# A fused hybrid layer on eight cores: projections into banks given by name, and three gated sums moved from VectorE to GpSimd

**Trace summary.** The page is one execution under the profiler, slowest core; times in us unless marked ns, Lnnn a source line. Parts: engine busy times, 40 slices in busy tenths (PEclk is TensorE's granted clock), DMA queues, the critical chain, the costliest instruction groups (busy, mean ns, idle before and its releaser), DMA issues.

```text
span 754.6 us, 9536 instructions; the slowest of 8 cores (744.5 to 754.6 us)
## 1 busy us (share of the span) xinstructions
PE 631.0 (84%) x3100; PEld 281.6 (37%) x3100; DVE 470.5 (62%) x550; ACT 409.8 (54%) x505; POOL 144.4 (19%) x178
## 2 busy tenths in 40 slices
PE   0458659968759979999977989999699999999993
PEld 0122224436314324444433434446244444344441
DVE  1257977687994547959979769920233256789313
ACT  1547785679752558756595684223122267766212
POOL 2001001010100100221133300211001026975300
PEclk9997886867657869999999999999889999999997
DMA  8997517391693515793333344899517765999932
GB/s 188 226 245 164 87 29 112 57 144 25 142 217 143 88 24 85 112 155 68 57 56 56 56 70 77 187 164 167 91 16 115 122 99 92 205 189 171 169 54 111
DMA packets 23190, 87.45 MB, mean 116 GB/s; under 512 B 2789, under 2 KB 3045, under 8 KB 22120
## 3 DMA queue, kind: packets, MB, share of 16 engines
q0 software_dynamic: 18720, 63.58, 52.8%
q1 hardware_dynamic: 4424, 23.27, 9.7%
HBM read 144.11 MB, written 6.30 MB: 199 GB/s over the span
## 4 chain that ended last, share of the span: by engine, by line
PE 51%; DVE 19%; ACT 12%; issue 10%; DMA 6%; DVEq 0%; SPq 0%; POOL 0%; ACTq 0%; POOLq 0%
PE psum_all L746 11%; PE psum_all L795 10%; PE psum_all L891 5%; PE psum_all L543 5%; PE psum_all L678 3%; PE psum_all L877 3%; DVE ft_p L1654 3%; DVE ft L1593 3%; DMA sb_wring<-win 3%; PE psum_all L733 2%; DMA x<-xs 2%; PE psum_all L508 2%; DVE ft_p L1657 2%; PE psum_all L854 2%; PE psum_all L531 2%
## 5 line engine op out<-in xcount | busy, mean ns | idle before, releaser
L746 PE MATMUL psum_all<-h,sb_wring 128*128 128x512 bf16 x768 | 176.5, 387 | 15.4 <-DVE ft L1596 9.8
L746 PEld LDWEIGHTS psum_all<-h,sb_wring 128*128 128x128 bf16 x768 | 75.3, 99 | 113.5 <-issue 32.6
L1593 DVE SCALAR_TENSOR_TENSOR ft<-psum_all,sb_pp,ft 128x1008 f32<-128x1008 f32 x48 | 60.5, 1261 | 29.3 <-ACT ft L1210 29.2
L1210 ACT ACTIVATE ft<-psum_all,sb_pp 128x1024 f32<-128x1024 f32 x48 | 57.3, 1199 | 35.1 <-PE psum_all L746 34.8
L1596 DVE SCALAR_TENSOR_TENSOR ft<-psum_all,sb_pp,ft 128x1008 f32<-128x1008 f32 x48 | 60.8, 1267 | 5.0
L795 PE MATMUL psum_all<-hid,sb_wring 128*128 128x512 bf16 x264 | 59.5, 382 | 0.8 <-DVE hid L1583 0.8
L459 PE MATMUL psum_all<-sb_csil,sb_wring 128*128 128x2 bf16 x384 | 11.8, 164 | 41.0 <-DMA sb_wring<-wada 20.4
L1654 DVE SCALAR_TENSOR_TENSOR ft_p<-psum_all,sb_pp,ft_p 128x510 f32<-128x510 f32 x48 | 35.7, 743 | 16.2 <-ACT ft_p L1271 16.2
L354 POOL DMA_DIRECT2D sb_wring<-wup x36 | 20.0, 558 | 129.7 <-PE psum_all L678 55.8
L877 PE MATMUL psum_all<-h_p,sb_wring 128*128 128x512 bf16 x192 | 42.6, 379 | 1.4 <-DVE ft_p L1657 1.4
L877 PE MATMUL psum_all<-h_p,wring 128*128 128x512 bf16 x192 | 42.2, 379 | 1.6 <-DVE ft_p L1657 1.6
(11 more groups left out here) (191 smaller groups left out, 1074.0 us busy)
## 6 DMA issues: line engine op xcount, KB each, us to landing
sb_wring<-wup POOLq DMA_DIRECT2D x36, 512.0 KB, 7.7
sb_wring<-wada POOLq DMA_DIRECT2D x24, 512.0 KB, 13.7
x<-xs SPq DMA_DIRECT2D x4, 2048.0 KB, 17.5
sb_wring<-wdn POOLq DMA_DIRECT2D x20, 384.0 KB, 13.0
sb_wring<-win POOLq DMA_DIRECT2D x13, 512.0 KB, 6.9
wring<-wup POOLq DMA_DIRECT2D x12, 512.0 KB, 10.0
wring<-wdn POOLq DMA_DIRECT2D x12, 384.0 KB, 15.4
xres<-xs SPq DMA_DIRECT2D x4, 1024.0 KB, 18.0
```

What stands on the lines that cost most here:

```text
L746: ins = pe.matmul(ps[:, b + t, :], lhsT=wcol(s, k, h), rhs=h2[:, k, cols(t)], start=k == 0, stop=k == 7)
L1210: act.activation(out=ft[:, o, h, :], in_=wide(b), func=AF.Identity, bias=pp[:, pcols("fb", fc)], scale=pp[:, pcols("fw", 48 + fc)]).then_i ...
L1593: dve.scalar_tensor_tensor(out=sv[:, :, 1:64], in0=pv[:, :, 0:63], scalar=pp[:, pcols("fw", fc)], in1=sv[:, :, 1:64], op0=ALU.mult, op1=AL ...
```

**Timings so far.**

| | before |
|---|---|
| time, median of 3 runs (lowest to highest) | 753.23 us (751.57 to 753.35) |
| the profiled execution: its time / span of its slowest core | 756.21 us / 754.6 us |
| spans of the 8 cores | 744.5 to 754.6 us |
| busy share of the span: TensorE, VectorE, ScalarE, GpSimd | 84%, 62%, 54%, 19% |
| mean granted TensorE clock of the cores | 0.893 to 0.934 of full speed |

**Task.**

```python
h = rms_norm(x, norm1) * (1 + sc1) + sh1                # sc1, sh1 ... = split(silu(c) @ w_ada + b_ada)
xr, yr, u, v = jnp.split(h @ w_in, 4)                   # 512 channels each
xc = dw_conv(xr, w, b, left=2)                          # 4 taps
r, i = sigmoid(xc @ w_a + b_a), sigmoid(xc @ w_x + b_x) # heads of 64 channels
a = exp(-8 * r * softplus(-lam))
b = sqrt(1 - a * a) * (i * xc)
hf, hb = scan(a, b, forward), scan(a, b, backward)      # each direction with its own gates
o_lru = gelu(yr) * (hf + hb)
o_sgu = gelu(u) * (sgu_ws @ gelu(v) + sgu_bs)           # within chunks of 128 positions
x = x + g1 * (concat(rms_norm(o_lru), rms_norm(o_sgu)) @ w_out)
# then norm2, a gated feed-forward part with a convolution of 3 taps, a residual, and a last norm
```

**Patch.**

- The banks of the projections `xr`, `y`, `u` and `v` are given by a table. The first two `y` projections and the second `u` and third `v` (`u` 1, `v` 2) now go to the pairs of the gates (G and H), and the modulation vectors go to G.
- The order of work follows on TensorE and ScalarE: `y` 0 and 1 stand ahead of the first gates of block 1, and ScalarE takes them before it empties the last `xr` projection; each `mods` comes later. VectorE no longer takes `mods(1)` ahead of its first scan.
- The weights of `win` 2 and 3 come ahead of four modulation weights, and the other loads follow suit.
- The gated sum of blocks 0, 1 and 2, `gelu(y) * (hf + hb)`, two operations on 128x1024 float32, runs on GpSimd, between its weight loads; that of block 3 stays on VectorE. Those who wait for the sums wait for GpSimd's signals.

The diff (`A, B, G, H` are the pairs that begin at banks 0, 2, 4 and 6; left out are the removal of `rot` and the same replacement of bank numbers in other helpers):

```diff
@@ -42,13 +42,17 @@
 ON_POOL = (3, 5, 7, 9, 11, 13, 15, 17)
 W = 1024
 
-SGU0 = 0
-
-MODBANK = {1: 2, 2: 2, 3: 0}
+MODG = 4
+
+A, B, G, H = 0, 2, 4, 6
+PBANK = {("xr", 2, "hi"): A, ("xr", 2, "lo"): B, ("xr", 3, "hi"): A, ("xr", 3, "lo"): B, ("y", 0): G, ("y", 1): H, ("y", 2): A,
+         ("y", 3): B, ("u", 0): A, ("u", 1): H, ("u", 2): B, ("u", 3): A, ("v", 2): H, ("v", 3): B, ("v", 0): A, ("v", 1): B}
 
 SQDVE = 2
 NSLOT, NSLOT2 = 6, 12
 MODB = 7
+
+GPOOL = 3
 
 MODS = [(0, 8), (8, 12), (12, 16), (16, 20), (20, 24)]
...
@@ -255,6 +260,14 @@
     def shid(j):
 
         return (g_shid if j in ON_POOL else s_hid).at(j)
+
+    def hs(c):
+
+        return (g_hs if c < GPOOL else v_hs).at(c)
+
+    def gated_sum(c):
+
+        return (g_ol if c < GPOOL else v_ol).at(c)
 
 
     freed = {}
@@ -311,8 +324,8 @@
 
 
 
-    wseq = [wada_d[u] for u in range(8)] + [win_d[0], win_d[1]] + [wada_d[u] for u in range(8, 12)]
-    wseq += [win_d[2], win_d[3], win_d[4]] + [wada_d[u] for u in range(12, 16)] + [win_d[5], win_d[6], win_d[7]]
+    wseq = [wada_d[u] for u in range(8)] + [win_d[0], win_d[1], win_d[2], win_d[3]] + [wada_d[u] for u in range(8, 12)]
+    wseq += [win_d[4], win_d[5]] + [wada_d[u] for u in range(12, 16)] + [win_d[6], win_d[7]]
     wseq += [wada_d[u] for u in range(16, 20)] + [wout_d[m] for m in range(4)]
     wseq_up = [wup_d[j] for j in range(NUP)]
     wseq += wseq_up[0:4] + [wada_d[u] for u in range(20, 24)] + wseq_up[4:6] + [win_d[0]] + wseq_up[6:7] + [win_d[1]] + wseq_up[7:]
@@ -358,6 +371,15 @@
             ring.taken += n
             load(ahead)
 
+        def gated(c):
+
+            f, b = unit(c, 1)[:, 1, :], unit(c, 2)[:, 1, :]
+            pool.wait_ge(*v_lru.at((c, 2, "h")))
+            pool.tensor_tensor(out=b, in0=f, in1=b, op=ALU.add).then_inc(*g_hs.up(c))
+            pool.wait_ge(*g_hs.at(c))
+            pool.wait_ge(*a_gelu.at(("y", c)))
+            pool.tensor_tensor(out=ol[:, c, :], in0=ol[:, c, :], in1=b, op=ALU.mult).then_inc(*g_ol.up(c))
+
         load(6)
         for u in range(8):
             use(1, min(5, 8 - u))
@@ -366,13 +388,16 @@
         use(1, 3)
         pool.dma_start(out=wsT[:].rearrange("p a b -> p (a b)"), in_=ws_d).then_inc(*sgu_in.up("ws", 16))
         load(5)
-        use(1)
+        use(3)
+        gated(0)
         for u in range(4):
             use(1)
-        use(3, 4)
+        use(2, 6)
+        gated(1)
         for u in range(4):
             use(1)
-        use(3, 4)
+        use(2, 4)
+        gated(2)
         for u in range(4):
             use(1)
         use(4, 4)
...
@@ -511,16 +529,15 @@
                 release(li, p_xr, (m, t))
 
         def xr2(m, half):
-            b = rot()
+            b = PBANK["xr", m, "hi" if half else "lo"]
             xr(m, 2 * half + 1, b + 1)
             xr(m, 2 * half, b)
 
         def mods(i):
 
-            b = rot()
-            bank(b, (v_mod, (i, 1)))
+            bank(MODG, (v_mod, (i, 1)))
             for u in range(*MODS[i]):
-                mod(u, b)
+                mod(u, MODG)
 
         def gate(c, u):
             src, d = UNITS[u]
@@ -536,7 +553,7 @@
             if m % 2 == 0:
                 held[name] = take()
             li, s = held[name]
-            b = rot()
+            b = PBANK[name, m]
             bank2(b, (a_gelu, (name, m)))
             for t in (1, 0):
                 for k in range(8):
...
@@ -625,37 +642,36 @@
         xr(1, 1, 1)
         xr(0, 0, 2)
         xr(1, 0, 0)
-        nslot[0] = 1
         xr2(2, 1)
         gate(0, 1)
         xr2(2, 0)
         gate(0, 2)
         xr2(3, 1)
         xr2(3, 0)
-        mods(1)
-        gate(1, 0)
         proj("y", p_y, 0)
         proj("y", p_y, 1)
+        gate(1, 0)
         gate(1, 1)
         proj("y", p_y, 2)
         gate(1, 2)
         proj("y", p_y, 3)
+        mods(1)
         proj("u", p_u, 0)
-        mods(2)
+        proj("u", p_u, 1)
         gate(2, 0)
-        proj("u", p_u, 1)
         proj("u", p_u, 2)
         gate(2, 1)
+        gate(2, 2)
         proj("u", p_u, 3)
-        gate(2, 2)
+        mods(2)
         vproj(2)
-        mods(3)
         gate(3, 0)
         vproj(3)
+        gate(3, 1)
         vproj(0)
-        gate(3, 1)
+        gate(3, 2)
         vproj(1)
-        gate(3, 2)
+        mods(3)
         pe.wait_ge(*sgu_in.at("ws"))
         for g in range(4):
             sgu(g)
...
@@ -939,17 +949,16 @@
             evac(m, t, slice(t * T, t * T + T), ps[:, b, :])
 
         def xr_lo(m):
-            b = rot()
             act.wait_ge(*p_xr.at((m, 0)))
             act.wait_ge(*p_xr.at((m, 1)))
-            evac(m, 1, slice(0, W), wide(b))
+            evac(m, 1, slice(0, W), wide(PBANK["xr", m, "lo"]))
 
         def tanh(c, u, kind):
             s, dc = unit(c, u), UNITS[u][1] * 4 + c
             n = 3 * c + u - 5
             if kind == "r" and n >= 0:
 
-                act.wait_ge(*(v_st, v_hs, v_ol)[n % 3].at(n // 3))
+                act.wait_ge(*(v_st.at, hs, gated_sum)[n % 3](n // 3))
             act.wait_ge(*p_gate.at((c, u, kind)))
             r = kind == "r"
             act.activation(out=s[:, 1 if r else 2, :], in_=wide(4 if r else 6), func=AF.Tanh,
@@ -974,9 +983,8 @@
                     *a_sqrt.up((c, u)))
 
         def gelu(name, sg, m, dst):
-            b = rot()
             act.wait_ge(*sg.at(m))
-            act.activation(out=dst, in_=wide(b), func=AF.Gelu_apprx_tanh).then_inc(*a_gelu.up((name, m)))
+            act.activation(out=dst, in_=wide(PBANK[name, m]), func=AF.Gelu_apprx_tanh).then_inc(*a_gelu.up((name, m)))
 
         def sq_s():
             for g in range(4):
...
@@ -1045,54 +1052,51 @@
         tanh(0, 2, "i")
         exps(0)
         sqrts(0)
+        y(0)
+        y(1)
+        tanh(1, 0, "r")
+        tanh(1, 0, "i")
         act.wait_ge(*v_conv.at((1, "lo", "far")))
         act.wait_ge(*v_lru.at((0, 2, "ix")))
         act.wait_ge(*v_cast.at((0, "lo")))
-        xr_hi(3, rot())
-        xr_lo(3)
-        rot()
-        y(0)
-        tanh(1, 0, "r")
-        tanh(1, 0, "i")
-        y(1)
+        xr_hi(3, PBANK["xr", 3, "hi"])
         tanh(1, 1, "r")
         tanh(1, 1, "i")
-        y(2)
+        xr_lo(3)
         tanh(1, 2, "r")
         tanh(1, 2, "i")
+        y(2)
+        exps(1)
+        sqrts(1)
         y(3)
         uu(0)
-        rot()
-        exps(1)
-        sqrts(1)
         uu(1)
         tanh(2, 0, "r")
         tanh(2, 0, "i")
         uu(2)
         tanh(2, 1, "r")
         tanh(2, 1, "i")
-        uu(3)
         tanh(2, 2, "r")
         tanh(2, 2, "i")
-        v(2)
-        rot()
         exps(2)
         sqrts(2)
-        v(3)
+        uu(3)
+        v(2)
         tanh(3, 0, "r")
         tanh(3, 0, "i")
-        v(0)
+        v(3)
         tanh(3, 1, "r")
         tanh(3, 1, "i")
-        v(1)
+        v(0)
         tanh(3, 2, "r")
         tanh(3, 2, "i")
+        v(1)
         exps(3)
         sqrts(3)
         sq_s()
         rstd("s", ("s", 3), wide(4), 512.0)
         for c in range(4):
-            act.wait_ge(*v_ol.at(c))
+            act.wait_ge(*gated_sum(c))
             act.activation(out=sql[:, c, :], in_=ol[:, c, :], func=AF.Square).then_inc(*a_sq.up(("l", c)))
         rstd(("l",), ("l", 3), wide(6), 512.0)
...
@@ -1446,11 +1450,11 @@
         ix(0)
         conv(2, 0)
         conv(2, 1)
-        mod(1, MODBANK[1])
         for c in range(4):
             for u in range(3):
                 scan(c, u)
-            gated(c)
+            if c >= GPOOL:
+                gated(c)
             if c == 0:
                 conv(3, 0)
                 conv(3, 1)
@@ -1463,9 +1467,10 @@
                     if c == 2 and u < 2:
                         sgu(u + 1)
             if c < 2:
-                mod(c + 2, MODBANK[c + 2])
+                mod(c + 1, MODG)
             if c == 2:
                 sgu(3)
+                mod(3, MODG)
                 dve.wait_ge(*v_mod.at((3, 1)))
                 scale(w2, 32, "norm2")
         normed()
...
```

More of the change, by code:

```diff
@@ L247, in _build @@
         "dve_nb", "dve_tap", "dve_fin", "dve_nst")]
-    v_cast, a_cast, a_asq, v_asq, v_st, v_b, g_b, g_hid, g_fin, a_fin, s_hid, g_shid = [sig(n) for n in (
-        "dve_cast", "act_cast", "act_asq", "dve_asq", "dve_st", "dve_b", "pool_b", "pool_hid", "pool_fin", "act_fin", "dve_shid", "pool_shid")]
+    v_cast, a_cast, a_asq, v_asq, v_st, v_b, g_b, g_hid, g_fin, a_fin, s_hid, g_shid, g_hs, g_ol = [sig(n) for n in (
+        "dve_cast", "act_cast", "act_asq", "dve_asq", "dve_st", "dve_b", "pool_b", "pool_hid", "pool_fin", "act_fin", "dve_shid", "pool_shid",
+        "pool_hs", "pool_ol")]
     def hsig(t, k):
@@ L488, in xr_h @@
             ins.then_inc(*p_xr.up((0, "h")))
[L490 to L495, removed]
         held = {}
@@ L550, in vproj @@
                 held["v"] = (take(), take())
-            b = rot()
+            b = PBANK["v", q]
             bank2(b, (a_gelu, ("v", q)))
@@ L565, in sgu @@
         def sgu(g):
-            b = rot()
```

(6 more changed lines are left out.)

**Predicted.** No engine is full from the last xr to the output projection; TensorE and ScalarE idle handing over bank pairs. From 753.2 us, 11 less 1 to 2, about 10 us, gave 743.5 us, between 738.5 and 750.

**Effect.** Faster: a run takes 0.57% less time than it did.

| | before | after |
|---|---|---|
| time, median | 752.83 us | 747.49 us |
| ratio, 95% interval | | 0.9943 (0.9926 to 0.9959) |
| spans of the 8 cores in the profiled execution | 744.5 to 754.6 us | 739.6 to 744.5 us |

The kernel became 0.57% faster, which is 4.3 us (3.1 to 5.6 by the interval; the two medians differ by 5.3). So the direction is right, and the size is about half of the forecast.

What follows compares the result with a forecast made beforehand.

Steps and rivals of the forecast that it cites:

- TensorE waits 9.53 us and ScalarE 7.18, and both waits go: Around the last xr projection: TensorE stands 9.53 us until ScalarE empties it, ScalarE then 7.18 for the first y.
- A gain of 11 us, and 1 to 2 us given back: First gelu's table load at 112.2 instead of 123.38, gaining 11 us; gates sharing G and H return 1 to 2.
- gates which wait for gelus: Gates sharing G and H must wait for gelus, like the 5.86 us wait at 159; priced 1 to 2 us.
- The base: The time before the change from which the forecast was counted: 753.2 us.
- Moving the sums off VectorE is worth about nothing: Three gated sums: 3 x 2 operations of about 1.22 us leave VectorE, largely slack, worth about nothing by itself.
- GpSimd's sums hold weight loads and TensorE starves, the way to the other side: A gated sum waiting for a scan blocks GpSimd's weight loads; with gates waiting for gelus, 757 us; slower 0.08.

**Why the prediction was right in direction and too large in size.**

**The main cause.** The gain comes from y 0 and 1 going into the free banks of the gates, and their gelu ahead of the emptying of the last xr projection. With that part alone undone, and all else kept, the stage from the first square root to the output's first product took, in one profiled execution of each kernel, 109.6 us (108.4 to 110.0 on the eight cores), against 103.05 with it (102.1 to 103.5) and 107.3 before the change. So in the stage this part is worth 6.6 us and the rest of the change costs 2.3; the difference is the 4.25 us gained there. At TensorE's last matmul the part is worth 6.7 us and the rest costs 0.4, as about 2 us come back behind the stage whether the part is undone or not. The times agree, but are less sharp: with the part undone the kernel took 0.9976 (0.9947 to 1.0005) of the time before, with it 0.9943 (0.9926 to 0.9959), and these intervals overlap.

**TensorE waits 9.53 us and ScalarE 7.18, and both waits go.** Right. The first gelu's table load came 3.25 us after the first square root, as soon as the square roots ended, instead of 14.4.

**A gain of 11 us, and 1 to 2 us given back.** This is the step that failed: the term for what is given back. It measured 6.9 us up to the end of the stage (a lead of 11.1 us at the first gelu, 4.25 at the end), and 4.9 up to TensorE's last matmul. The lead at one mark was taken as time saved, and only one later wait was priced, that of gates which wait for gelus. ScalarE's wait for a u projection that stands behind such gates hardly changed: 3.8 us before (the fourth u), 3.9 after (the third; medians of the cores, as all that follows). The lead went elsewhere:

- About 4 us of it were work that had only changed places. Before, ScalarE emptied the last xr projection (4.4 us) and then waited 7.1 us; now it does the emptying behind the first y. Only the wait was saved, and 2.7 us of smaller waits in front of block 1's exponentials: ScalarE idled 12.4 us there before, and 2.6 after.
- More work moved behind later marks. Two gelus (u 3 and v 2, 1.0 us each) that stood ahead of block 2's exponentials stand behind its square roots now. The work itself is much the same, 62.8 us from the first square root to the exponentials of block 3 before, and 63.5 after.
- The waits behind block 1's exponentials grew from 8.1 to 11.8 us: by 2.1 us for VectorE's squares of block 2, which GpSimd's sum slowed, and by 1.2 us for the v projections (5.4 instead of 4.2). That is 9.8 us less idle in front and 3.7 more behind, and a lead of 5.2 us at the exponentials of block 3. Another 0.9 us went behind that mark.

The longer waits behind do not come from ScalarE's being early, but from the rest of the change: with y 0 and 1 put back they were 12.8 us. ScalarE comes back from the square roots of block 2 with three v projections still to be made, each behind gates that wait for ScalarE, where before the change one was running and one was left. With half of the matmuls of these three left out, the exponentials of block 3 came 3.9 us earlier and the ratio fell to 0.9906 (0.9874 to 0.9937), an interval that overlaps that of the kernel after. This shows what these waits are worth, not that another order would be rid of them, which was not tried.

**The base.** The forecast was read from the slowest core of the profile, where the stage took 110.1 us at a mean granted clock of 0.906 over the span. The median of the 8 cores was 107.3.

**Moving the sums off VectorE is worth about nothing.** Near enough: with the sums back on VectorE the ratio was 0.9959 (0.9939 to 0.9979), and the stage 104.15 us on the median core, with 102.5 to 105.4 on single ones. But it was not slack that made it so. While GpSimd made the first two sums, three of VectorE's instructions took 7.8 to 8.1 us instead of 3.50 to 4.05, which costs VectorE about 4 us a sum to save 2.45; beside the third it lost 2.4. And with the sums back, the 2.1 us that ScalarE waits for the squares went, but its wait for the next v projection grew from 0 to 1.1 us to 2.5 to 4.3.

The Trainium skill, "SBUF — State Buffer", section "Who interferes with whom", says that a VectorE instruction with two inputs in SBUF contends with a GpSimd instruction that reads SBUF. The trace agrees for the taps, which read two tiles (4.05 to 8.09 us), and for the squares, which read one tile twice (3.50 to 7.81 us).

**GpSimd's sums hold weight loads and TensorE starves, the way to the other side.** It did not happen. TensorE did wait 4.4 us for the last win weights, but GpSimd issued that load when the last u projection had freed its slot, ahead of its sum. And with this wait taken off the v projections the ratio was 0.9956 (0.994 to 0.9972): TensorE stood 8 us later instead, and the next projection started at a granted clock of 0.50 and took 6.12 us instead of 3.66 (on one core; 4.6 to 6.1 on the eight).

**What stays open.** Which part of the rest of the change makes the stage 2.3 us longer was not isolated. With the sums put back on VectorE, with the weight wait taken away, and with both, the stage took 104.15, 104.7 and 102.5 us, so none of these accounts for it; the later banks and the order of ScalarE's later work were not undone on their own. Nor is it known where the 2 us behind the stage come from.

**What to carry to other kernels.**

When a wait is removed at the head of a chain of engines in lockstep, don't count the lead at the next mark: take the engine that the stage turns on, write down its busy time and each of its waits up to the end of the stage, and ask of every later wait whether it stays. Work that only moves behind the mark is no gain. And size a forecast on the median core, with the slowest as a bound.

**What was not expected of the hardware.**

- TensorE's restart: after 8 us of standing, with 1.15 us of work in them, it ran at a granted clock of 0.50 (1.2 GHz), and a projection of 3.65 us took 6.12. A wait beside another engine's work can be the cheaper place for that restart: with the wait for the weights, the slow projection (6.33 us) lay mostly beside ScalarE's square roots, and the stage was 1.6 us shorter. The Trainium skill, "TensorE: Matmul & The Clock Gate", section "Part 1: The HAM clock gate (the "warmup" mystery)", states two levels of that clock, 1.2 and 2.4 GHz; the windows shown agree, with 0.50 and 1.00.
- Most of the contention fell on VectorE. Beside VectorE's taps GpSimd's second operation on 128x1024 float32 took 3.10 us, and 2.35 where it began ahead of VectorE's product (in the third sum on one core of the run without the weight wait), so it lost about 0.8 us; VectorE's three taps lost 4.0 (4.05 to 8.09).
- With the sums back on VectorE, the first v projection started 5.4 to 7.7 us after the issue of the load of 512 KB that it waits for, on eight cores that issue their loads in the same order.
